# Output projection and feed-forward part joined to one ordered tail, convolution taps read from PSUM, down-projection between up-projections

### Which function is being tuned?

```python
h = rms_norm(x, norm1_g[l]) * (1 + scale1) + shift1
x = x + gate1 * hybrid_token_mixer(h, ...)      # ends in concat([y_attn, y_ssm]) @ w_out
h = rms_norm(x, norm2_g[l]) * (1 + scale2) + shift2
x = x + gate2 * conv_ffn(h, ...)

def conv_ffn(h, w_up, conv_w, conv_b, w_down):
    u = causal_dwconv(h @ w_up, conv_w, conv_b)
    g, val = jnp.split(u, 2, axis=-1)
    return (jax.nn.silu(g) * val) @ w_down
```

### What does the change do?

The last three barriers of a sequence fall away. One order, `tail_order`, runs through output projection, second norm and feed-forward part on every engine, and also through the first norm of the next sequence, whose separate stage stays for the first sequence alone. The output weights are loaded during attention, and the rows' scaling and the first transposes move into the last head. Both halves of an output product are summed in one PSUM bank; DVE applies the gate, POOL the residual. In the feed-forward part, rawf is gone: ACT writes tap 2 with the bias from PSUM into agv (2 buffers, each with gate and value half), DVE adds taps 1 and 0 from PSUM, and POOL makes a correction for the first two positions of a block, which DVE adds. ACT copies two positions of halo. The SiLU and product of a unit (`m`) come after the taps of the next unit (`u`) in each engine's order. The 8 down-projection tiles (`d`) of a block stand between the units 1 to 5 of the next block; those of the last block stay at the end.

```diff
+LAST_HEAD = {2: [("wu", 0)], 14: [("ra", 0)], 22: [("ra", 1)], 34: [("ra", 2)], 36: [("t", 0)], 39: [("t", 1)]}
+for _j, _k in enumerate((10, 18, 30)):
+    for _i in range(4):
+        LAST_HEAD[_k + _i] = LAST_HEAD.get(_k + _i, []) + [("sa", 4 * _j + _i)]
+        LAST_HEAD[_k + 5 + _i] = LAST_HEAD.get(_k + 5 + _i, []) + [("sc", 4 * _j + _i)]
...
+WDN_AT = {1: (0, 0), 3: (0, 2), 5: (0, 4), 7: (0, 6), 9: (0, 20), 11: (1, 8), 12: (1, 10), 14: (1, 12), 15: (1, 14), 17: (1, 16), 18: (1, 18)}
...
+def tail_order(b, last):
+
+    for tt in range(16):
+        if tt < 14:
+            yield ("t", tt + 2)
+        for nch in range(2):
+            yield ("o", tt, nch)
+            n = 2 * tt + nch
+            if n < 4:
+                yield ("sa", 12 + n)
+            if n == 4:
+                yield ("ra", 3)
+            if 5 <= n < 9:
+                yield ("sc", 7 + n)
+            if n == 7:
+                yield ("wu", NWU - 1)
+            if nch and tt:
+                yield ("r", tt - 1)
+            q4, k = divmod(n - 11, 8)
+            if q4 >= 0 and k < 4:
+                yield ("nt", 1, q4, 2 * k)
+                yield ("nt", 1, q4, 2 * k + 1)
+    for tb in range(4):
+        for j in range(NJ):
+            idx = tb * NJ + j
+            yield ("u", idx)
+            if idx:
+                yield ("m", idx - 1)
+            if tb < 3 and j in (6, 12, 18):
+                yield ("c", tb, j // 6 - 1)
+            if tb and j == 0:
+                yield ("c", tb - 1, 3)
+            if tb and 1 <= j <= 5:
+                for k in {1: (0,), 2: (1, 2), 3: (3, 4), 4: (5, 6), 5: (7,)}[j]:
+                    yield ("d", tb * 4 - 4 + k // 2, k % 2)
+            if idx == 0:
+                yield ("r", 15)
+            if idx in (3, 4, 5, 6):
+                yield ("nt", 1, 3, 2 * idx - 6)
+                yield ("nt", 1, 3, 2 * idx - 5)
+            if idx in WDN_AT:
+                yield ("wd",) + WDN_AT[idx]
+            if not last:
+                for (xb, xj, x0, nb, nj) in ((2, 7, 0, 2, 12), (2, 15, 4, 3, 7), (3, 8, 8, 3, 13), (3, 16, 12, 4, 0)):
+                    if tb == xb and 0 <= j - xj < 4:
+                        yield ("x", x0 + j - xj)
+                    if tb == nb and 0 <= j - nj < 4:
+                        yield ("nt", 0, x0 // 4, 2 * (j - nj))
+                        yield ("nt", 0, x0 // 4, 2 * (j - nj) + 1)
+    if not last:
+        for k in range(8):
+            yield ("nt", 0, 3, k)
+    yield ("m", 4 * NJ - 1)
+    for k in range(8):
+        yield ("d", 12 + k // 2, k % 2)
...
+        if h == 7:
+            for u in LAST_HEAD.get(k, []):
+                yield u
...
+    yT = r.ring("yT", 3, [128, 16, 128], BF16)
...
+    wout = [place(YR, "wout", [128, 8, 1024], BF16), place(YR + 98 * KB + 512, "wout", [128, 8, 1024], BF16)]
...
+    actT = r.one("actT", [128, NACT, 512], BF16)
...
-    rawf = r.ring("rawf", 4, [128, 514])
-    fhalo = r.one("fhalo", [128, NJ, 2, 2])
-    ag = r.ring("ag", 2, [128, 512])
-    av = r.ring("av", 2, [128, 512])
...
+    agv = r.ring("agv", 2, [128, 2, 512])
+    tb2 = r.ring("tb", 2, [128, 512])
...
+            elif kind == "o":
+                tt, nch = s[1:]
+                u = PS.take("W", "out", b, tt, nch)
                 e.wait_ge(*u.empty)
...
+                e.wait_ge(*PS.of("yt", b, tt, 0).out)
+                e.wait_ge(*PS.of("yt", b, tt, 1).out)
+                e.wait_ge(*d_wout[0].at(b))
+                e.wait_ge(*d_wout[1].at(b))
+                for k in range(16):
+                    i = e.mm(u.t[:], yT[tt % 3][:, k, :], wout[k // 8][:, k % 8, nch * 512:(nch + 1) * 512], k == 0, k == 15)
...
+            elif kind == "d":
+                tt, nch = s[1:]
+                tb, i4 = tt // 4, tt % 4
+                e.wait_ge(*d_wdn[0].at(b, 20))
+                e.wait_ge(*d_wdn[1].at(b, 18))
+                u = PS.take("N", "dn", b, tt, nch)
+                e.wait_ge(*u.empty)
+                for j in range(NJ):
+                    e.wait_ge(*f_act.at(b, tb, j))
+                    i = e.mm(u.t[:], actT[:, (tb * NJ + j) % NACT, i4 * 128:(i4 + 1) * 128], wdn[:, j, nch * 512:(nch + 1) * 512],
+                             j == 0, j == NJ - 1)
+                i.then_inc(*u.filled)
 
...
                     e.wait_ge(*u.full)
-                    e.wait_ge(*f_head.at(b, idx, gv))
-                    if idx >= 2:
-                        e.wait_ge(*f_mac.at(b, idx - 2, gv, 2))
-                        e.wait_ge(*f_tail.at(b, idx - 2, gv))
-                    e.act(rawf[(j * 2 + gv) % 4][:, 2:514], u.t[:], AF.Copy).then_inc(*u.drained)
-                for gv in range(2):
-                    ch = gv * NJ + j
-                    e.wait_ge(*PS.of("up", b, idx, gv).out)
+                    if tb < 3:
+                        if tb:
+                            e.wait_ge(*f_corr.at(b, tb - 1, corr_part(j)))
+                        e.act(fhalo[:, gv, j, :], u.t[:, 510:512], AF.Copy).then_inc(*f_tail.tick(b, idx, gv))
                     if idx >= 2:
                         e.wait_ge(*f_act.at(b, (idx - 2) // NJ, (idx - 2) % NJ))
-                    e.act(acs_[gv][:], rawf[(j * 2 + gv) % 4][:, 0:512], AF.Identity,
-                          scale=pfm[:, ow + ch * 3:ow + ch * 3 + 1], bias=pfm[:, ob + ch:ob + ch + 1]).then_inc(
+                    e.act(agv[idx % 2][:, gv, :], u.t[:], AF.Identity,
+                          scale=pfm[:, ow + ch * 3 + 2:ow + ch * 3 + 3], bias=pfm[:, ob + ch:ob + ch + 1]).then_inc(
                               *f_acc.tick(b, idx, gv))
-                e.wait_ge(*f_mac.at(b, idx, 0, 2))
-                e.act(ag[j % 2][:], ag[j % 2][:], AF.Silu).then_inc(*f_silu.tick(b, idx))
+            elif kind == "m":
+                e.wait_ge(*PS.of("up", b, c, 0).out)
+                e.act(agv[c % 2][:, 0, :], agv[c % 2][:, 0, :], AF.Silu).then_inc(*f_silu.tick(b, c))
...
+                if tt:
+                    e.wait_ge(*x1_set.at(b, tt - 1, nch))
+                e.tt(tb1[nch][:], u.t[:], gate_bc[:, nch * 512:(nch + 1) * 512], ALU.mult).then_inc(*u.drained)
...
+                a = agv[idx % 2]
+                if tb:
+                    e.wait_ge(*f_acc.at(b, idx, 1))
+                    e.wait_ge(*f_corr.at(b, tb - 1, corr_part(j)))
+                    e.tt(a[:, :, 0:2], a[:, :, 0:2], fcorr[:, :, j, :], ALU.add).then_inc(*f_mac.tick(b, idx, 0, 0))
+                    e.wait_ge(*f_mac.at(b, idx, 0, 0))
+                for t in (1, 2):
+                    for gv in range(2):
+                        ch = gv * NJ + j
+                        u = PS.of("up", b, idx, gv)
+                        e.wait_ge(*(f_acc.at(b, idx, gv) if t == 1 else f_mac.at(b, idx, gv, 1)))
+                        e.stt(a[:, gv, t:512], u.t[:, 0:512 - t], pfm[:, ow + ch * 3 + 2 - t:ow + ch * 3 + 3 - t],
+                              a[:, gv, t:512], ALU.mult, ALU.add).then_inc(*(f_mac.tick(b, idx, gv, 1) if t == 1 else u.drained))
+            elif kind == "m":
+                idx = c
+                e.wait_ge(*PS.of("up", b, idx, 1).out)
+                if idx >= NACT:
+                    e.wait_ge(*PS.of("dn", b, (idx - NACT) // NJ * 4 + 3, 1).full)
+                e.tt(actT[:, idx % NACT, :], agv[idx % 2][:, 0, :], agv[idx % 2][:, 1, :], ALU.mult).then_inc(
+                    *f_act.tick(b, idx // NJ, idx % NJ))
...
+    def sp_attn(e, b):
+        e.dma(wout[1][:], scr_w[8:16].rearrange("k p c -> p k c")).then_inc(*d_wout[1].tick(b))
+        e.wait_ge(*PS.of("v", b, 15, 1).full)
+        e.dma(wout[0][:], scr_w[0:8].rearrange("k p c -> p k c")).then_inc(*d_wout[0].tick(b))
+        e.wait_ge(*PS.of("s1", b, 6, 3, 15).full)
         e.dma(gate_bc[:], scr_g[0, b:b + 1, :].partition_broadcast(128)).then_inc(*d_gbc[0].tick(b))
...
-            for q4 in range(4):
-                pe_norm(e, b, 0, q4, xn_a)
-            meet(e, count)
+            if b == 0:
+                for q4 in range(4):
+                    pe_norm(e, b, 0, q4, xn_a)
+                meet(e, count)
             pe_ssd(e, b)
             meet(e, count)
             pe_attn(e, b)
-            meet(e, count)
-            pe_out(e, b)
-            meet(e, count)
-            pe_ffn(e, b)
+            pe_tail(e, b)
             meet(e, count)
 ```

More of the change, by code:

```diff
@@ L176 @@
 NWU = 5
+NACT = 28
 NPT = 8
@@ L674, in build @@
         "y_off", "y_sum", "yg_set", "y_ssq", "y_eps", "y_rstd", "ys_set"))
[L675 to L680, removed]
+    d_wout, d_gbc = slots("d_wout", 2), slots("d_gbc", 2)
+    a_ssq, a_eps, a_rstd, a_scaled, x1_set = (sig(n) for n in ("a_ssq", "a_eps", "a_rstd", "a_scaled", "x1_set"))
+    d_wup, d_wdn = slots("d_wup", NWU), slots("d_wdn", 2)
+    f_tail, f_acc, f_mac, f_silu, f_act, f_corr, f_cp, f_add = (sig(n) for n in (
+        "f_tail", "f_acc", "f_mac", "f_silu", "f_act", "f_corr", "f_cp", "f_add"))
     def pf(name, i=0, n=1):
@@ L818, in pe_ssd, with pe_turn @@
                 t.then_inc(*u.filled)
```

(254 more changed lines are left out.)

234 lines of the change are left out of this document (62 added, 172 removed).

### What does the profiler show before the change?

One profiled execution on the slowest core, in us unless ns is written; L12 is line 12 of the kernel. 1 busy time (PEld: TensorE's weight loads), 2 busy tenths in 40 slices (PEclk: granted clock), 3 DMA queues, 4 the chain that ended last, 5 costly groups with the idle time before them and its releaser, 6 DMA issues.

```text
span 3286.9 us, 52671 instructions; the slowest of 8 cores (3259.7 to 3286.9 us)
## 1 busy us (share of the span) xinstructions
PE 2576.3 (78%) x14824; PEld 1301.3 (40%) x14824; DVE 1623.5 (49%) x2786; ACT 1735.7 (53%) x3102; POOL 1127.3 (34%) x2100
## 2 busy tenths in 40 slices
PE   1157777899968978988964777779998697898897
PEld 1143333355544433433423333335555353343343
DVE  0047776234422255856633777724443124675755
ACT  0346454388883443735534655536888344463643
POOL 1144445011115733433325444511111474343332
PEclk8578888999988989999987888889999898999999
DMA  9652220201025164745624322020001614564652
GB/s 171 201 103 41 40 36 8 39 16 20 8 58 127 47 105 88 131 94 98 116 76 121 50 34 40 15 39 14 14 14 28 147 58 90 97 123 89 110 109 59
DMA packets 78454, 236.22 MB, mean 72 GB/s; under 512 B 9334, under 2 KB 13558, under 8 KB 77146
## 3 DMA queue, kind: packets, MB, share of 16 engines
q0 software_dynamic: 52768, 158.42, 29.4%
q1 hardware_dynamic: 25404, 74.42, 7.0%
HBM read 369.83 MB, written 21.38 MB: 119 GB/s over the span
## 4 chain that ended last, share of the span: by engine, by line
PE 42%; DVE 16%; ACT 13%; issue 12%; DMA 7%; POOL 7%; another core or an unknown queue 1%; ACTq 1%; POOLq 1%; DVEq 1%; SPq 0%
PE ps L114 35%; DVE ag L139 8%; ACT ag L124 5%; PE ps L117 4%; ACT rawf L124 3%; PE ps L121 3%; DMA wof<-w_out 3%; DMA wout<-scr_wout 2%; POOL x L127 2%; POOL xn L136 2%; POOL tb L127 2%; DVE yv L127 1%; DVE acc L139 1%; DMA wv<-w_v 1%; ACT junk L124 1%
## 5 line engine op out<-in xcount | busy, mean ns | idle before, releaser
L114 PE MATMUL ps<-hT,wup 128*128 128x512 bf16 x2816 | 625.5, 381 | 57.8 <-ACT rawf L124 37.3
L114 PEld LDWEIGHTS ps<-hT,wup 128*128 128x128 bf16 x2816 | 270.7, 98 | 411.1 <-issue 99.5
L114 PE MATMUL ps<-wdn,actT 128*128 128x512 bf16 x1408 | 329.0, 396 | 71.1 <-DVE actT L127 71.1
L124 ACT ACTIVATE PT<-ps 128x512 bf16<-128x512 f32 (+3 forms) x640 | 317.0, 529 | 68.7 <-PE ps L114 54.9
L124 ACT ACTIVATE rawf<-ps 128x512 f32<-128x512 f32 x352 | 188.6, 586 | 274.8 <-POOL rawf L143 244.7
L139 DVE SCALAR_TENSOR_TENSOR ag<-rawf,pfm_sb,ag 128x512 f32<-128x512 f32 x352 | 266.5, 757 | 110.2 <-ACT ag L124 91.5
L158 POOL TENSOR_SCALAR_AFFINE_SELECT PT<-PT 128x128 bf16<-128x128 bf16 x256 | 72.2, 292 | 679.2 <-ACT PT L124 675.6
L114 PE MATMUL ps<-hT,wqk 128*128 128x512 bf16 x1024 | 266.3, 384 | 30.6 <-DMA wqk<-w_qk 30.6
L114 PE MATMUL ps<-wout,yT 128*128 128x512 bf16 x1024 | 230.9, 385 | 65.5 <-DMA wout<-scr_wout 65.5
L139 DVE SCALAR_TENSOR_TENSOR av<-rawf,pfm_sb,av 128x512 f32<-128x512 f32 x352 | 263.3, 748 | 19.0 <-DVE av L139 0.9
L143 POOL COPY fhalo<-rawf 128x2 f32<-128x2 f32 x352 | 112.5, 320 | 434.7 <-ACT rawf L124 434.7
(11 more groups left out here) (185 smaller groups left out, 4621.5 us busy)
## 6 DMA issues: line engine op xcount, KB each, us to landing
wup<-w_up POOLq DMA_DIRECT2D x176, 512.0 KB, 6.1
wx<-w_xbc POOLq DMA_DIRECT2D x96, 256.0 KB, 3.8
xt<-x SPq DMA_DIRECT2D x32, 512.0 KB, 4.1
x<-x SPq DMA_DIRECT2D x32, 512.0 KB, 3.7
y<-x SPq DMA_DIRECT2D x32, 512.0 KB, 2.7
wa<-w_ada POOLq DMA_DIRECT2D x6, 2048.0 KB, 25.2
wdn<-w_down POOLq DMA_DIRECT2D x4, 2816.0 KB, 44.8
wof<-w_out SPq DMA_DIRECT2D x16, 512.0 KB, 5.1
```

What stands on the lines that cost most here:

```text
L114: return NO_INST if self.h is None else self.h.matmul(out, lhsT=lhsT, rhs=rhs, start=start, stop=stop)
L124: return NO_INST if self.h is None else self.h.activation(out=out, in_=in_, func=func, **kw)
```

### How fast was the old version?

| what | us |
|---|---|
| median of 3 runs (range) | 3288.41 (3286.84 to 3292.85) |
| the profiled execution's own time | 3288.44 |
| its span on core 7, the slowest | 3286.9 |
| spans of the 8 cores | 3259.7 to 3286.9 |
| PE busy | 2576.3 (78%) |
| DVE busy | 1623.5 (49%) |
| ACT busy | 1735.7 (53%) |
| POOL busy | 1127.3 (34%) |
| PE idle for DMA wout<-scr_wout, two sequences | 65.5 |
| PE idle for DVE actT ahead of down-projections | 71.1 |

### What happened to the run time?

Change in run time: -2.9%.

The changed kernel is faster: ratio to the kernel before 0.9712, 95% interval 0.9688 to 0.9735, which is 95 us less. The runs that carry the ratio took 3194.55 and 3196.62 us; three more ran with a lower granted clock on one half of the chip, took 3281.74 to 3419.66 us, and are left out here and in the experiments. The forecast was 3215 us, 3125 to 3295.

A forecast was written before the change was run, and what follows sets the result against it. It took five feed-forward units a block as bound by PE and the other 17 by the two-buffer agv chain; 3288 - 124 - 68 + 15 + 86 + 18 = 3215 us, range 3125 to 3295.

The forecast's parts named there:

- Output stage: Output stage: loses its wait for weights, barriers and ACT-POOL chain, runs at PE work, 206 to about 144 us, minus 124.
- The norm: Norm of the second sequence: goes into the first sequence's feed-forward part, minus 68 us, about 15 given back there.
- The feed-forward loop: Feed-forward units: with two agv buffers DVE idles while ACT fills, about 5.7 us a unit, plus 86 us for both sequences.
- the four taps: Step of a feed-forward unit on DVE: four taps of 0.74 us each, within the unit's 5.7 us.
- Down-projections between up-projections: Feed-forward blocks: five units with down-projections bound by PE, about 51 us; the other 17 by the agv chain, 97 us.
- Attention: Squares and scaling put into the last head, and weight loads beside those of v and the up-projection: plus 18 us.
- The rival: Feed-forward units: agv hand-over costs 1.2 us a unit more, 160 us in all, kernel about 3340 us; chance of slower 0.14.
- Block 0: First feed-forward block: taps need only the first ACT pass, so 4.7 us a unit; 112 us in the sum.

### Why was the prediction right, and which terms were off?

The kernel got 95 us faster (0.9712 of the time before, 0.9688 to 0.9735), where 73 to 75 us (3288 to 3215) had been forecast. The main cause is the output stage: it became pure PE work and fell from 206 to 132 us for each sequence. The second sequence's norm went under PE work as well, and together these gains exceed what a new loop in the feed-forward part costs. By stages on core 7, whose span fell by 93.5 us:

| term, us, both sequences | forecast | measured |
|---|---|---|
| output stage | -124 | -146 |
| second sequence's norm, less what it costs inside | -53 | -46 |
| feed-forward part, without that norm | +86 | +57 |
| attention and what stands before it | +18 | +41 |
| sum | -73 | -94 |

The stages are set off by first and last instructions: attention ends at 963 and 2538 us before and at 989 and 2487 after; the first up-projection comes at 1179 and 2751 before and at 1122 and 2620 after. The wait before the first up-projection (9 and 8 us before) is booked with the feed-forward part, as the forecast did. The forecast took the norm's stage at 68 us; with its barriers it was 73 (1712 to 1785), 6 are left (1713 to 1719), and 21 are given back. Every term has the forecast sign. That the sum came within 21 us is in part luck: the output stage and the feed-forward part came out 51 us better than forecast, attention and the norm 30 us worse.

**Output stage: right, under-sized.** I said that it would run at its PE work, 144 us. It did: 132 us, with PE busy for 132. Before, PE waited 58 us in this stage of the first sequence: 33.6 for the output weights, 15.4 for POOL's normed rows at its end, 5.6 for ACT's scaling, and 3 in small pieces; the second sequence has 56. So 113 of the 146 us are waits. Of these the early load of the output weights is tested: with these loads put back to the end of attention alone, the kernel took 33 us more. The end of the other waits is read from the traces; no run took apart the barriers, the bank that sums both halves, and the gate on DVE. The remaining 33 us are PE's own time, 297 before and 264 after. Here the forecast was short by 24 (144 against 132 for each sequence), and 15 of that is work that PE now makes elsewhere: 48 transposes in the last head of attention (3.1 us in the first sequence) and 32 in block 0 of the feed-forward part (4.4 us), for each sequence. The rest goes with an unbroken stream at a granted clock of 1.00, the 2.4 GHz level, where it was 0.93 from 1000 to 1169 us before.

**The norm: right.** I said minus 68 with 15 given back. With that norm put back into its own stage the kernel took 48 us more, and the feed-forward part of the first sequence was 21 us shorter.

**The feed-forward loop: right mechanism, over-sized.** I said that ACT may write a unit's buffer only after the product of the unit two before, which DVE makes just ahead of its next taps, so that two ACT passes stand in the open: 5.7 us a unit. The trace shows this loop at 5.29 us, with DVE idle for 1.70 of it and ACT waiting 369 us for products. The largest mis-sized step is the four taps: I took 4 x 0.74 us, but issued back to back they take 2.72, as each starts before the one ahead has ended. Blocks 1, 2 and 3 of the second sequence were 143, 142 and 132 us against 148, 148 and 140 forecast. A third buffer alone made the kernel 158 us faster (0.9221 of the time before against 0.9712), with a unit of 3.49 us and blocks of 114 us that are all PE. The same two buffers with the product back behind its own taps gave 50 us and 4.61 us a unit; ACT's wait for the ring was gone, but its fill stood behind the SiLU. That shows the loop, and shows that it is made of both: two buffers, and a product that comes one unit late.

**Down-projections between up-projections: right as a mechanism of the loop.** I said that the units beside them are bound by PE and the others by the loop. Put back in one piece they cost 47 us with two buffers, and nothing that can be measured with three (3031 against 3037 us). Their worth lies in giving PE work while DVE's slower loop catches up.

**Attention: under-sized.** I allowed 18 us for the work put into the last head and for the loads. It was 41. About 14 us of it is at its start, beside the load of the output weights: on core 7 the gap before the first product with w_v grew from 23.8 to 32.8 us in the first sequence and from 23.2 to 28.3 in the second. With the output weights loaded late it was 21.5 and 19.5, so the early load is the cause. The greater part, about 25 us, is in the last head. There ACT makes twelve squares of 1.05 us between its exponentials, PE makes the transposes named above, and PE waits for ACT's exponentials (7.2 us from 925 to 989 us on core 7; no such wait in the kernel before from 939 to 963). This part is read from the trace alone; no run took the squares out.

**The rival** was a hand-over 1.2 us dearer a unit, 160 us in all. I put the kernel at 3340 us with it; by its own sum it would be 3215 + 160 = 3375. The trace puts the loop 0.4 us under my sum, not over it.

**Block 0** came out at 107 to 111 us, as forecast (112), but that was luck: I had the loop at 4.7 us a unit set it. PE waits for w_up instead (14.2 us in block 0 of the first sequence). The DMA share there is 0.97, and a w_up tile lands 16.7 us after issue, against 6.2 in block 0 before, where the share was 0.75; the 11 loads of w_down now go out between them. With the third buffer block 0 still took 112 us, so the ring was not its bound. That the w_down loads are what slows w_up is likely but was not tested by a run. These weights are float32 in memory and land as bfloat16, so the 158 GB/s that land in block 0 are about 316 GB/s read, an estimate. The Trainium skill, "DMA: Bandwidth & Descriptors", Specifications, gives about 358 GB/s as the HBM limit of one core; the mean of this block comes near it, while single slices of 3 us landed up to 204 GB/s, by the same estimate about 400 read, so the trace does not show it as a hard limit.

The taps cost the same from PSUM as from SBUF: 743 ns against 757 and 748 before. The Trainium skill, "VectorE: DVE Perf Modes", section "Why PSUM operands drop a tier", says that a float32 operation with a PSUM operand runs at the plain rate; the trace agrees, and shows that these float32 taps had no faster rate to lose. So dropping rawf, the copy in SBUF, saved ACT its copies and cost the taps on DVE nothing.

### What carries over to other kernels?

When an order is changed so that a consumer comes one step later, count again how many buffers are alive. With the product one unit late, two buffers were the bound and a third took 158 us off. With the product in its own unit two buffers were no longer waited for, but an in-order engine then stood behind the SiLU, and only 50 us were gained. The late order and the third buffer belong together. Busy shares don't show such a loop (DVE was busy for 82 of 142 us); the time from one product to the next, with who ended each idle piece, does. Work put between other work to keep an engine busy was worth 47 us while the loop was there and nothing measurable once it was gone, so try the buffer first.

### What was not expected of the hardware?

- The granted clock of the output stage rose from 0.87 to 1.00 when PE had no wait in it. That of core 7 as a whole rose from 0.903 to 0.924. Small waits did not always lower it: block 1 of the first sequence, with PE busy for 120 of 145 us, ran at 1.00, block 2, with 125 of 148, at 0.95.
- Four DVE taps of 743 ns each, issued back to back, took 2.72 us and not 2.97: each starts before the recorded end of the one ahead, so the recorded duration of one overstates what a row of four costs by some 9%.
- A load took far longer with others beside it: a w_up tile landed 16.7 us after issue at a DMA share of 0.97, with 11 loads of w_down among its 23, and 6.2 us after issue at a share of 0.75 without them.
